# Retention's keys, states, scores and outputs in four PSUM banks, shared out anew

### What does this kernel compute?

```python
proj = rms_norm(x, norm_mix) @ w_in
q, k, v, g, u = split(proj)              # 512 columns each
q = rotary(q); k = rotary(k) * 128 ** -0.5
# chunkwise, forward and (strictly) backward, summed
scores = einsum('bhncd,bhnmd->bhncm', qc, kc) * inner_decay
inner  = einsum('bhncm,bhnme->bhnce', scores, vc)
kv     = einsum('bhncd,bhnce->nbhde', kc * zeta, vc)
r_prev = scan(r -> chunk_decay * r + kv_n)
cross  = einsum('bhncd,nbhde->bhnce', qc, r_prev) * xi
o = fwd + bwd
o = o * rsqrt(mean(o * o, axis=-1) + 1e-6) * gn_gain
ret = silu(g) * o
```

### What does the change do?

Two banks are given to the states (4 and 6, in turn) and two to the scores (5 and 7, in turn), and the outputs' four blocks go to banks 6, 7, 5, 6. The keys' two halves change places (7, then 6). The waits of TensorE follow the new owners of each bank. No instruction is added, removed or put elsewhere on any engine.

```diff
+        def keys_bank(n):
+            return 7 - n
+        def state_bank(r):
+            return 4 if r % 2 == 0 else 6
+        def score_bank(c):
+            return 5 if c % 2 == 0 else 7
+        def out_bank(b4):
+            return (6, 7, 5, 6)[b4]
...
             if n < 2:
                 if h > 0:
-                    tensor.wait_ge(*v_on[s, h - 1, 2 + n])
+                    tensor.wait_ge(*v_on[s, h - 1, 1 + 2 * n])
...
-                else:
-                    tensor.wait_ge(*v_R[s, h, r - 1])
+                elif r >= 2:
+                    tensor.wait_ge(*v_R[s, h, r - 2])
...
-                if c > 0:
-                    tensor.wait_ge(*v_Sm[s, h, c - 1])
-                elif h > 0:
-                    tensor.wait_ge(*v_Sm[s, h - 1, 7])
+                if c >= 2:
+                    tensor.wait_ge(*v_Sm[s, h, c - 2])
+                elif c == 0 and h > 0:
+                    tensor.wait_ge(*v_on[s, h - 1, 2])
...
-                out = pbf(6 + b4 % 2)[:, (c % 2) * 256:(c % 2 + 1) * 256]
+                out = pbf(out_bank(b4))[:, (c % 2) * 256:(c % 2 + 1) * 256]
-                if c % 2 == 0 and b4 >= 2:
-                    tensor.wait_ge(*v_on[s, h, b4 - 2])
+                if c == 0:
+                    tensor.wait_ge(*v_R[s, h, 5])
+                if c == 2:
+                    tensor.wait_ge(*v_Sm[s, h, 7])
+                if c == 4:
+                    tensor.wait_ge(*v_Sm[s, h, 6])
+                if c == 6:
+                    tensor.wait_ge(*v_on[s, h, 0])
```

More of the change, by code:

```diff
@@ L907, in act_ret @@
                     scalar.wait_ge(*p_mean[s, h, b4 - 2])
-                scalar.activation(out=sq[b4 % 2], in_=pbf(6 + b4 % 2), func=AF.Square).then_inc(*a_sq(s, h, b4))
+                scalar.activation(out=sq[b4 % 2], in_=pbf(out_bank(b4)), func=AF.Square).then_inc(*a_sq(s, h, b4))
             if n in (13, 15, 17, 19):
@@ L1306, in dve_ret @@
                         vector.wait_ge(*a_Rbf[s, h - 1, 6])
-                    vector.tensor_copy(out=R32, in_=pbf(4)[:, 0:256]).then_inc(*v_R(s, h, r))
+                    vector.tensor_copy(out=R32, in_=pbf(state_bank(r))[:, 0:256]).then_inc(*v_R(s, h, r))
                 else:
                     vector.wait_ge(*a_Rbf[s, h, r - 1])
-                    vector.scalar_tensor_tensor(out=R32, in0=R32, scalar=G256[h], in1=pbf(4)[:, 0:256], op0=ALU.mult, op1=ALU.add).then_inc(*v_R(s, h, r))
+                    vector.scalar_tensor_tensor(out=R32, in0=R32, scalar=G256[h], in1=pbf(state_bank(r))[:, 0:256], op0=ALU.mult, op1=ALU.add).then_inc(*v_R(s, h, r))
             if 2 <= n < 10:
@@ L1316, in dve_ret @@
                 for a in range(2):
-                    inst = vector.tensor_tensor(out=Sm[:, c, a, :], in0=pbf(5)[:, a * 256:(a + 1) * 256], in1=Dm[:, h, 128 - 128 * a:384 - 128 * a], op=ALU.mult)
+                    inst = vector.tensor_tensor(out=Sm[:, c, a, :], in0=pbf(score_bank(c))[:, a * 256:(a + 1) * 256], in1=Dm[:, h, 128 - 128 * a:384 - 128 * a], op=ALU.mult)
                 inst.then_inc(*v_Sm(s, h, c))
@@ L1325, in dve_ret @@
                     vector.wait_ge(*g_mixr[s, h - 1, b4 + 2])
-                vector.scalar_tensor_tensor(out=on[b4 % 2], in0=pbf(6 + b4 % 2), scalar=gain[:, h:h + 1], in1=sd, op0=ALU.mult, op1=ALU.mult).then_inc(*v_on(s, h, b4))
+                vector.scalar_tensor_tensor(out=on[b4 % 2], in0=pbf(out_bank(b4)), scalar=gain[:, h:h + 1], in1=sd, op0=ALU.mult, op1=ALU.mult).then_inc(*v_on(s, h, b4))
         def scan_done(s, hf, m):
@@ L1629, in pe_ret @@
                     i = n * 8 + j
-                    inst = tensor.transpose(out=pbb(6 + n)[:, j * 128:(j + 1) * 128], in_=kT[:, i * 128:(i + 1) * 128], identity=ident)
+                    inst = tensor.transpose(out=pbb(keys_bank(n))[:, j * 128:(j + 1) * 128], in_=kT[:, i * 128:(i + 1) * 128], identity=ident)
                 inst.then_inc(*p_trk(s, h, n))
@@ L1637, in pe_ret @@
                         tensor.wait_ge(*a_oln[s, h - 1, 3])
-                else:
-                    tensor.wait_ge(*v_R[s, h, r - 1])
+                elif r >= 2:
+                    tensor.wait_ge(*v_R[s, h, r - 2])
                 for d, (K, c) in enumerate(((Kf, r), (Kb, 7 - r))):
                     for a in range(2):
-                        inst = tensor.matmul(pbf(4)[:, d * 128:(d + 1) * 128], lhsT=K[:, c * 2 + a, :], rhs=V[:, c * 2 + a, hs], start=a == 0, stop=a == 1)
+                        inst = tensor.matmul(pbf(state_bank(r))[:, d * 128:(d + 1) * 128], lhsT=K[:, c * 2 + a, :], rhs=V[:, c * 2 + a, hs], start=a == 0, stop=a == 1)
                 inst.then_inc(*p_kv(s, h, r))
@@ L1645, in pe_ret @@
                 c = n - 2
-                if c > 0:
-                    tensor.wait_ge(*v_Sm[s, h, c - 1])
-                elif h > 0:
-                    tensor.wait_ge(*v_Sm[s, h - 1, 7])
+                if c >= 2:
+                    tensor.wait_ge(*v_Sm[s, h, c - 2])
+                elif c == 0 and h > 0:
+                    tensor.wait_ge(*v_on[s, h - 1, 2])
                 tensor.wait_ge(*g_rot[s, h, 0, c // 2])
                 for a in range(2):
-                    inst = tensor.matmul(pbf(5)[:, a * 256:(a + 1) * 256], lhsT=kT[:, (c * 2 + a) * 128:(c * 2 + a + 1) * 128], rhs=qT[:, c * 256:(c + 1) * 256], start=True, stop=True)
+                    inst = tensor.matmul(pbf(score_bank(c))[:, a * 256:(a + 1) * 256], lhsT=kT[:, (c * 2 + a) * 128:(c * 2 + a + 1) * 128], rhs=qT[:, c * 256:(c + 1) * 256], start=True, stop=True)
                 inst.then_inc(*p_sc(s, h, c))
```

2 lines of the change are left out of this document (1 added, 1 removed).

### What does the profiler show before the change?

One profiled execution on the slowest core, in us unless ns is written; L12 is line 12 of the kernel. 1 busy time (PEld: TensorE's weight loads), 2 busy tenths in 40 slices (PEclk: granted clock), 3 DMA queues, 4 the chain that ended last, 5 costly groups with the idle time before them and its releaser, 6 DMA issues.

```text
span 2939.4 us, 39850 instructions; the slowest of 8 cores (2919.1 to 2939.4 us)
## 1 busy us (share of the span) xinstructions
PE 2459.5 (84%) x12936; PEld 1212.4 (41%) x12936; DVE 1829.6 (62%) x2338; ACT 1279.4 (44%) x1929; POOL 867.5 (30%) x975
## 2 busy tenths in 40 slices
PE   0186866597977799989987987699989989999998
PEld 0143423254533344434444633344434444444443
DVE  7954788545444597778545544498678545763762
ACT  1244333555444454245355444455245254552541
POOL 3002265422054433133122053333133121331330
PEclk9698988798998799999998998799999999999999
DMA  8248655358441451322478410441332574513212
GB/s 88 68 90 214 121 74 69 108 195 275 172 66 39 162 189 65 127 110 99 167 256 289 164 51 12 158 179 72 115 117 78 200 234 153 179 72 115 75 53 95
DMA packets 126056, 379.68 MB, mean 129 GB/s; under 512 B 20928, under 2 KB 59456, under 8 KB 110016
## 3 DMA queue, kind: packets, MB, share of 16 engines
q1 hardware_dynamic: 86320, 343.07, 33.4%
q0 software_dynamic: 39536, 34.07, 8.4%
HBM read 311.32 MB, written 119.26 MB: 146 GB/s over the span
## 4 chain that ended last, share of the span: by engine, by line
PE 71%; DVE 11%; ACT 6%; issue 6%; DMA 5%; POOL 0%; DVEq 0%; SPq 0%; ACTq 0%; POOLq 0%
PE ph L1807 30%; PE ph L1788 15%; PE ph L1616 6%; PE ph L1749 5%; PE ph L1559 3%; PE ph L1526 3%; DVE big L1167 2%; ACT big L897 1%; PE ph L1732 1%; DMA x_s<-big 1%; DVE big L1317 1%; PE ph L1499 1%; PE ph L1500 1%; PE ph L1664 1%; ACT big L915 1%
## 5 line engine op out<-in xcount | busy, mean ns | idle before, releaser
L1807 PE MATMUL ph<-big 128*128 128x512 bf16 x4224 | 924.0, 382 | 23.0 <-DMA big<-wU_s 21.5
L1807 PEld LDWEIGHTS ph<-big 128*128 128x128 bf16 x4224 | 415.7, 98 | 530.2 <-issue 39.4
L1788 PE MATMUL ph<-big 128*128 128x512 bf16 x2112 | 456.8, 379 | 0.0
L1443 DVE SCALAR_TENSOR_TENSOR big<-ph,big 128x1023 f32<-128x1023 f32 x264 | 338.3, 1281 | 136.8 <-ACT big L1015 70.3
L1616 PE MATMUL ph<-big 128*128 128x512 bf16 x1152 | 314.0, 424 | 9.5 <-DVE big L1298 8.9
L1788 PEld LDWEIGHTS ph<-big 128*128 128x128 bf16 x2112 | 206.6, 98 | 249.2
L766 POOL TENSOR_TENSOR big<-big 128x1023 bf16<-128x1023 f32 x66 | 155.9, 2362 | 318.2 <-ACT big L990 318.2
L730 POOL TENSOR_TENSOR big<-big 128x512 bf16<-128x512 f32 x96 | 129.4, 1348 | 405.3 <-DVE big L1298 405.0
L689 POOL TENSOR_SCALAR big<-big 128x1 f32<-128x1 f32 x144 | 44.1, 306 | 635.7 <-ACT big L997 379.6
L1298 DVE TENSOR_TENSOR big<-ph,big 128x512 f32<-128x512 f32 x192 | 128.4, 685 | 138.2 <-ACT big L885 120.1
L997 ACT ACTIVATE big<-big 128x1024 bf16<-128x1024 f32 x48 | 50.7, 1057 | 352.7 <-DVE big L1426 352.7
(11 more groups left out here) (192 smaller groups left out, 3474.2 us busy)
## 6 DMA issues: line engine op xcount, KB each, us to landing
big<-wU_s SPq DMA_DIRECT2D x66, 1024.0 KB, 4.7
big<-x SPq DMA_DIRECT2D x96, 512.0 KB, 6.5
x_s<-big SPq DMA_DIRECT2D x48, 512.0 KB, 5.0
big<-x_s SPq DMA_DIRECT2D x48, 512.0 KB, 3.7
y<-big SPq DMA_DIRECT2D x48, 512.0 KB, 2.7
big<-wD_s SPq DMA_DIRECT2D x3, 5632.0 KB, 22.3
big<-s5sum_s SPq DMA_DIRECT2D x6, 2048.0 KB, 13.1
big<-s5far_s SPq DMA_DIRECT2D x6, 2048.0 KB, 10.8
```

The source lines that it names most:

```text
L1443: vector.scalar_tensor_tensor(out=A_[:, vg, p + 1:p + 1 + n], in0=z[:, 0:n], scalar=cw[:, ch, 0:1], in1=A_[:, vg, p + 1:p + 1 + n], op0=AL ...
L1788: inst = tensor.matmul(pbf(down_bank(i) + hf), lhsT=lhsT, rhs=wdn[:, c, hf * 512:(hf + 1) * 512], start=c == 0, stop=c == NCT - 1)
L1807: inst = tensor.matmul(ph[u % 2 * 2 + vg][:, hf * 512:(hf + 1) * 512], lhsT=wup[n % NWU][:, kt, vg, (c % 2) * 128:(c % 2 + 1) * 128], rhs= ...
```

### How long did it take before?

| | |
|---|---|
| median of the runs shown | 2956.87 us (2950.21, 2956.87, 3293.95) |
| profiled execution | 2940.89 us, span 2939.4 us |
| busy, share of the span | TensorE 84%, VectorE 62%, ScalarE 44%, GpSimd 30% |
| chain that ended last | TensorE 71%, VectorE 11%, ScalarE 6%, issue 6%, DMA 5% |
| mean granted TensorE clock of a core | 0.932 to 0.942 |
| head stage, s = 1, first state product to the end of the last round | 821.16 to 996.94 us |

### What did the forecast say?

Waits bound the rounds of s = 1, VectorE those of s = 0. Savings of 94 and 35.5 us, together 130, taken as 115: 2940.9 - 115 = 2826, times 1.0043 gives 2838 us; range 2808 to 2886.

### Faster or slower?

The edit saved 4.1% of the run time.

The kernel after takes 2833.95 us (median), against 2975.93 for the kernel before in the same session: a ratio of 0.9593, with a 95% interval of 0.9565 to 0.9621. Both medians take in slower executions (3190.56 us after, with a granted clock of 0.81 on one die; 2995.0 and 3293.95 before), and the ratio is that of the others alone, 2833.4 by 2953.5 us on the mean. Its profiled execution spans 2831.7 us on the slowest core (2939.4 before). The mean granted clock of a core is 0.944 to 0.954 (0.932 to 0.942 before).

What follows compares the result with a forecast made beforehand.

Steps and rivals of the forecast that it cites:

- States and scores: Second round of s = 1, first state product to projection 3: 14.5 us instead of 21.1, 6.6 saved, bounds 0 and 8.5.
- Outputs: Second round of s = 1, projection 3 to last mean: three banks give 13.7 us instead of 20.1, 6.4 saved.
- Keys: Last mean to next first state product: the 10.0 us chain through ScalarE's key copies stays, perhaps 0.2 us more.
- New waits: Output 0 waits for step 5's state update, output 2 for the last mask; the latter hidden by 1.4 us.
- Rival 4: Output 2 waits for the last mask, holding up all outputs behind it: 41 us more; chance 0.03.
- The rounds of s = 1 and 2: Head-stage rounds of these two sequences: 47 us saved per sequence, 94 us together.
- Rival 1, the clock: TensorE stays at 1.2 GHz through the states section in s = 1 and 2: only 89 us saved; chance 0.14.
- s = 0, 35.5 us: Four rounds of s = 0, from VectorE's idle time: 8, 10, 10.5 and 7 us saved, between 0 and 46.
- VectorE above 90%: Sign in the profile after: VectorE busy above 90% in s = 0 between the first rotation and the last.
- The feed-forward weights: Feed-forward start: first weights land 16.0 us after issue, hidden by the 17.8 us last round, by about 2 us.
- The discount of 15 us and the 0.4%: Savings cut from 130 to 115 us for slow projections and hops; median taken as 0.4% above the profiled time.
- GpSimd, charged nothing: Rounds of s = 0: GpSimd busy 32.9 us, leaving 14 of a 47 us round, so no loss from denser work.

Runs made afterwards that it cites:

- the kernel with shared keys: Kernel after, with VectorE instead of ScalarE making the four scaled copies of the keys' first half in s = 1 and 2: 2817.36 us, ratio 0.9552 to before.

### Why was the prediction near, and where it missed?

The forecast was 2838 us and the time 2833.95. That is nearer than its parts were, in part by luck: one term was too large by a third on core 2 and by half on the mean, time came back that no term had, and a discount covered both. Means below are over the eight cores, from the starts of the first state products in their timelines.

- **States and scores, 6.6 us a round.** From the first state product to projection 3 the second round took 21.1 us (core 2) and now takes 12.4 (core 6): 8.7 saved, over the prediction's upper bound of 8.5. 1.7 of the 2.1 us above the forecast stand ahead of the section that the prediction worked through: the gate projection behind the first state product took 3.5 us in the kernel before (at 870.27) and now 1.67 for seven matmuls (842.60), so on core 6 it too came back to 2.4 GHz. On the other seven cores it did not quite (on core 2 it takes 2.76 us, at 834.57), and there the stretch is 13.7 to 14.1 us, where 14.5 was forecast. On the mean it fell from 19.8 to 13.8, by 6.0. Taken from the gate projection's end the steps on core 6 are as forecast: projection 2 is 8.6 us behind the first state (10.4 - 1.7 = 8.7 forecast), projection 3 12.4 (14.5 - 1.7 = 12.8). What is late next was named rightly: the last score, 0.84 us.
- **Outputs, 13.7 us from projection 3 to the last mean.** 854.54 to 868.25 is 13.7, as forecast, and so it is on all eight cores. Before it took 20.1 on core 2, whose rows made the sum, and 19.1 on the mean: 5.4 us saved there.
- **Keys.** 868.25 to 878.25 is 10.0 us, with a wait of 3.33. Right.
- **New waits.** Outputs 0 and 2 wait for nothing in that round. Rival 4 did not come up.
- **The rounds of s = 1 and 2.** 12.2, 11.3, 11.8 and 11.3 us saved in s = 1 on the mean (12.0, 12.8, 12.2 and 10.0 forecast): 46.7 us in s = 1 and 44.3 in s = 2, against 47 each.
- **Rival 1, the clock.** The first two rounds of s = 1 ran at 1.00 and 0.99 of the full clock on core 6, the third at 0.94; on all the cores these are 0.99 to 1.00, 0.95 to 0.99 and 0.89 to 0.94. It came back.
- **s = 0, 35.5 us. This is the step that failed.** On core 2 the gain was 26.6 us, on the mean 22.8. The terms of 8, 10 and 7 came as 7.8, 9.4 and 7.2 (the last round took 35.9 us and takes 28.7); the 10.5 of the third round came as 2.3. (On the mean of the eight cores the four are 5.0, 8.0, 2.9 and 7.0.) The prediction took VectorE's idle time of a round as what can be won, and did not ask where in the round it lay. Core 2 before, the third round of the earlier trace rows cut at the end of the last scan product:

```profile
497.54:532.85 35.31, 22.52 (x116) 11.12 (x117) 33.16 (x49) 10.61 (x19) 16.57 (x13) 0.85 0.48 58
532.85:552.91 20.06, 9.85 (x51) 4.66 (x49) 6.61 (x10) 18.55 (x26) 17.15 (x15) 0.76 0.41 156
```

  and after:

```profile
478.37:511.55 33.18, 24.00 (x118) 10.87 (x118) 33.08 (x49) 10.21 (x19) 16.58 (x13) 0.85 0.49 61
511.55:531.46 19.91, 7.12 (x34) 3.51 (x35) 6.60 (x11) 18.43 (x26) 16.99 (x15) 0.66 0.43 152
```

  Of the 15.6 us of idle time 13.4 lie behind the scan, where ScalarE is busy 18.55 of 20.06 us with copies, Ln, Exp and keys. The stretch took 20.06 us before and takes 19.91 (20.3 and 19.9 on the mean of the cores); only the 2.15 us ahead of it were won. GpSimd is busy there for 16.99 of 19.91 us too, but the chain that ended last runs through ScalarE's squares, Ln, Exp and copies there and holds nothing of GpSimd. ScalarE's timeline after shows the same place: it waits for the scan's last product, and the copies then stand ahead of the next square, Ln and Exp.

```profile
511.61 1.70 ACT L951 ACTIVATE big<-big 64x1792 bf16<-64x1792 f32 x1 [4.75 <-DVE big L1375]
513.22 0.39 ACT L952 ACTIVATE big<-big 64x240 bf16<-64x240 f32 x1
513.51 0.57 ACT L920 ACTIVATE big<-ph 128x512 bf16<-128x512 f32 x1
513.99 0.67 ACT L927 ACTIVATE big<-ph,big 128x512 f32<-128x512 f32 x1
```

  That the sign "VectorE above 90%" fails in that round (39.68 of 53.09 us, 75%) and holds in the other two (93%, 94%) is the same error. Besides, core 2 was not typical: the last scan product ended 161.3 us after the first state there, and 154.0 to 157.6 on the other cores, against 140.8 to 142.0 on all of them after.
- **The feed-forward weights, hidden by 2 us.** The stage starts without a wait. But on core 2 a later piece is waited for 2.30 and 2.58 us at 983.6 and 1832.9, and all its waits for weights grew from 21.5 to 32.7 us. This was not in the sum: the four head rounds of the three sequences lost 113.8 us on the mean, the cores' mean span 105.4 (2931.5 to 2826.0); 8.4 came back elsewhere. On core 2 it is 127.0 and 108.4, so 18.6 came back, of which 11.2 are these waits. On the mean they grew by 2.2 us only; TensorE's waits for VectorE in the output projection (L1775 for L1412) grew by 2.4. Where the rest went was not followed.
- **The discount of 15 us and the 0.4%.** The discount stood for projections that stay slow and for hops. On core 2, whose rows made the sum, the rounds of s = 1 and 2 gave 49.6 + 50.8 = 100.4 us against the undiscounted 94, so there it was not needed. The sum then reads 129.5 - 8.9 (s = 0) + 6.4 (s = 1 and 2) - 18.6 (given back) = 108.4, where 115 was forecast: the discount covered most of what the sum had wrong or left out. The profiled execution was to take 2826 us and takes 2833.25; the 0.4% put on top for the median did not show (2833.95), and that made good the rest.
- **GpSimd, charged nothing.** Its busy time in the three stretches of s = 0 is as in the earlier trace rows (32.15, 32.86, 33.58 us). Its product of two bf16 operands, mean of the line over 372 to 530 us: first in the kernel after, then without the scan.

```profile
...
L748 POOL TENSOR_TENSOR big<-big 128x512 bf16<-128x512 bf16 x14 | 21.1, 1504 | 0.0
```

```profile
...
L748 POOL TENSOR_TENSOR big<-big 128x512 bf16<-128x512 bf16 x12 | 13.9, 1161 | 0.0
```

  1.50 us beside the scan and 1.16 without it. The Trainium skill (SBUF — State Buffer, section Who interferes with whom) says that a VectorE instruction with two SBUF inputs contends with GpSimd's reads, and here the two runs agree with it. VectorE, which sets the pace of s = 0, lost more: in the kernel after (core 6) the scan's products of 128x64, 128x960 and 128x1024 took 0.27, 1.14 and 1.22 us where no GpSimd product overlapped them, and 0.98, 1.67 and 1.60 where one did. Over the 116 products, 65 of them overlapped, the difference makes some 36 us of s = 0, an estimate from these means and their counts. Both losses were in the kernel before as well (GpSimd's product 1.60 us, some 36 us for the scan), so the change neither added to them nor took from them.

### What carries over to other kernels?

Here a second bank paid at once for the result that is drained last in a step, and for the one drained before it only after that: look which wait ends last before banks are shared out. Where a stage is bound by one engine, do not add up its idle time; cut the stage at the last instruction that this engine contributes, and ask of each idle piece whether the wait that is removed ends it. And take the terms from several cores: the slowest core of one profile had 4 to 7 us in one stage that the others did not have. Before a bound engine's busy time is taken as its work, look what the same instruction takes when no other engine runs beside it.

### What did the runs show of the hardware?

- VectorE makes four scaled copies of 128x512 bf16 from PSUM in 1.65 us, ScalarE in 2.42 (timelines of the kernel with shared keys, at 860.28 and 861.84).
- The scan's VectorE products of two SBUF inputs, cut to one group of 32, took 0.17 us or, in 48 of 116 cases, 0.94 on the mean, each of these ending with a GpSimd product (core 6). VectorE's rotations, which read one input from PSUM, took 0.68 us beside GpSimd's products and 0.69 without.
- The small tail copy of the scanned states, 64x240, takes 0.39 us on ScalarE each time; on VectorE it took 0.27 us once, beside no GpSimd product, and 1.24 to 1.34 us three times, beside one each time. Why was not tried.
